# VectorE's work reordered around the second chunk's outputs, and another schedule of heads, look-ups, gates and expert rows

## What was changed

In the mixer, `y_add` is split in `y_sum` (skip term plus PSUM) and `y_gate` (times the gate). At step 37 VectorE now does the state, the carry, the score product, the sum and the two scaled copies of the tokens before the residual and the weight split; the samples' decay moves behind them, and its exponential behind the one of the fourth chunk. In the expert stage heads come every 5 items (6 before) and the second four start at 27 (34), look-ups start at 24 and 54 (29 and 63) and take 7 items (10), gates run from item 65 to 135 (79 to 139), and rows follow another table. The fetches before the first v-item are spread over the items 138 to 142. The full diff:

```diff
--- before.py
+++ after.py
@@ -33,8 +33,8 @@
 NDB = NC
 DT = NP - P
 NIT = 2 * PH + PK
-HEAD_AT = [0, 6, 12, 18, 34, 40, 46, 52]
-LOOK = [29, 63]
+HEAD_AT = [0, 5, 10, 15, 27, 33, 39, 45]
+LOOK = [24, 54]
 QITEM = [n + 2 * s for n in HEAD_AT for s in range(2)]
 UITEM = [m for m in range(NIT) if m not in QITEM]
 GTK = 32
@@ -847,12 +847,12 @@
                 a.preload_act_table(ACT.Exp)
                 exps(0)
                 exps(1)
-                a.wait_ge(S("lss"), 2)
-                a.activation(Ls[:, :, :], Ls[:, :, :], ACT.Exp).then_inc(S("lexp"), 1)
             if n == 37:
                 exps(2)
             if n == 38:
                 exps(3)
+                a.wait_ge(S("lss"), 2)
+                a.activation(Ls[:, :, :], Ls[:, :, :], ACT.Exp).then_inc(S("lexp"), 1)
             if n == 41:
                 a.wait_ge(S("ymm"), NC)
                 a.wait_ge(S("yg"), 2 * NC)
@@ -996,7 +996,7 @@
             v.tensor_tensor(Ls[:, :, :], Ls[:, :, :], am, ALU.subtract).then_inc(S("lss"), 1)
 
         def scores(c):
-            v.wait_ge(S("lexp"), c + 1 if c < 2 else c + 2)
+            v.wait_ge(S("lexp"), c + 1)
             v.wait_ge(S("cbm"), 2)
             l4 = L[c][:, :, :].rearrange("p (g j) l -> p g j l", g=NG)
             v.tensor_tensor(l4, l4, CBm[:, c, :, :].unsqueeze(2).broadcast_to([P, NG, HG, P]), ALU.mult
@@ -1034,7 +1034,7 @@
             v.tensor_tensor(ce[:, c % 2, :, :], ce[:, c % 2, :, :],
                             xs[:, 9:10, chunk(c)].broadcast_to([P, HG, P]), ALU.mult).then_inc(S("cem"), 1)
 
-        def y_add(c):
+        def y_sum(c):
             v.wait_ge(S("ymm"), c + 1)
             v.wait_ge(S("szs"), 2)
             for b in range(2):
@@ -1042,6 +1042,8 @@
                     m = v.scalar_tensor_tensor(out=xs[:, t, chunk(c)], in0=xs[:, t, chunk(c)], scalar=col("d_skip", t),
                                                in1=PS[:, 4 + b, (t % 4) * P:(t % 4 + 1) * P], op0=ALU.mult, op1=ALU.add)
                 m.then_inc(S("yad"), 1)
+
+        def y_gate(c):
             for b in range(2):
                 v.wait_ge(S("yad"), 2 * c + b + 1)
                 v.tensor_tensor(xs[:, 4 * b:4 * b + 4, chunk(c)], xs[:, 4 * b:4 * b + 4, chunk(c)],
@@ -1120,7 +1122,13 @@
                 lo(n + 1)
             if i is not None:
                 conv(i)
-            if 37 <= n <= 40:
+            if n == 37:
+                state_add(0)
+                carry(1)
+                scores(1)
+                y_sum(0)
+                state_in(1)
+            if 38 <= n <= 40:
                 state_add(n - 37)
             if n == 36:
                 state_in(0)
@@ -1132,31 +1140,31 @@
                                     smS[:, q, :].unsqueeze(2).broadcast_to([64, HG, HD]), ALU.mult
                                     ).then_inc(S("xdw"), 1)
             if n == 40:
-                y_add(3)
+                y_sum(3)
+                y_gate(3)
             if OL0 <= p < OS0:
                 lru_add(p - OL0)
             if OL0 <= p and n + 1 < NW:
                 lo(n + 1)
             if n == 36:
                 scores(0)
+            if n == 37:
+                l_min(2)
+                y_gate(0)
                 sample_decay()
-            if n == 37:
-                state_in(1)
-                carry(1)
-                scores(1)
-                y_add(0)
-                l_min(2)
             if n == 38:
                 carry(2)
                 l_min(3)
                 scores(2)
                 state_in(2)
-                y_add(1)
+                y_sum(1)
+                y_gate(1)
             if n == 39:
                 carry(3)
                 scores(3)
                 state_in(3)
-                y_add(2)
+                y_sum(2)
+                y_gate(2)
             if n == 1:
                 v.wait_ge(S("small_in"), 48)
                 v.wait_ge(S("mm"), 1)
@@ -1282,7 +1290,7 @@
                 v.tensor_tensor(BTb[:, :, :], PS[0:64, 6, P:2 * P].unsqueeze(1).broadcast_to([64, NB, P]),
                                 segm[:, :].unsqueeze(2).broadcast_to([64, NB, P]), ALU.mult).then_inc(S("cbm"), 1)
             if n == 39:
-                v.wait_ge(S("lexp"), 3)
+                v.wait_ge(S("lexp"), 5)
                 v.wait_ge(S("cbm"), 4)
                 v.tensor_tensor(Ls[:, :, :], Ls[:, :, :], CBs[:, :].unsqueeze(1).broadcast_to([64, HG, 32]), ALU.mult
                                 ).then_inc(S("lss"), 1)
@@ -1387,9 +1395,9 @@
     acts = nc.dram_tensor("acts", [PK, P, DT], F32, kind="Internal").ap()
     VI = NIT
     NALL = NIT + PK
-    TURN = 77
-    G0 = 79
-    GEND = 139
+    TURN = 63
+    G0 = 65
+    GEND = 135
 
     def need(e, name, v):
 
@@ -1412,7 +1420,7 @@
 
         return range(units_upto(n - 1), units_upto(n))
 
-    ROWS = [(46, 0), (78, 36), (VI - 1, 146), (NALL - 5, 2 * IDC)]
+    ROWS = [(32, 0), (54, 22), (64, 24), (GEND - 1, 154), (GEND + 6, 156), (NIT + 3, 164), (NALL - 5, 2 * IDC)]
 
     def rows_upto(n):
 
@@ -1463,12 +1471,13 @@
                 load_g(1)
             if m < NALL:
                 ring.load(sp, m)
-            if n == GEND:
+            if n == GEND + 3:
                 sp.wait_ge(S("gw0"), 16 * ((NGB + 1) // 2))
                 sp.wait_ge(S("gw1"), 16 * (NGB // 2))
                 load_g(0)
-                for i in range(3):
-                    load_a(i)
+                load_a(0)
+            if n in (GEND + 5, GEND + 7):
+                load_a((n - GEND - 3) // 2)
             g = m - 7 - VI
             if g >= -2 and g % 4 == 2 and g // 4 + 4 < PK // 4:
                 i = g // 4 + 4
@@ -1676,6 +1685,11 @@
             a.wait_ge(S("hfd"), i + 1)
             need(a, "wmm", VI + 4 * (i - 1) if i >= 2 else 0)
             a.copy(Hh[:, i % 2, :, :], Aq[:, i % 3, :, :]).then_inc(S("hhi"), 1)
+
+        def sparse_act(n):
+            if rows_upto(n) >= IDC > rows_upto(n - 1):
+                a.wait_ge(S("sdt"), IDC)
+                a.activation(coef[:, :], dots[:, :], ACT.Gelu_apprx_tanh).then_inc(S("cf"), 1)
 
         def exps(g):
             a.preload_act_table(ACT.Exp)
@@ -1709,6 +1723,7 @@
                 one_hot_act(j)
             for j in units(n):
                 gate_out(j)
+            sparse_act(n)
             if n == NIT - 1:
                 h_hi(0)
         for n in range(NIT, NALL):
@@ -1719,9 +1734,7 @@
             g = n - VI
             if g % 4 == 1 and g // 4 + 1 < PK // 4:
                 h_hi(g // 4 + 1)
-            if rows_upto(n) >= IDC > rows_upto(n - 1):
-                a.wait_ge(S("sdt"), IDC)
-                a.activation(coef[:, :], dots[:, :], ACT.Gelu_apprx_tanh).then_inc(S("cf"), 1)
+            sparse_act(n)
 
     def vector(v):
         v.wait_ge(S("root"), 4)
@@ -1884,7 +1897,6 @@
             v.tensor_scalar(gd[:, 80 * g + 64:80 * g + 80], sm[:, NDB * 64:], gm[:, 1, 16:17], None, ALU.mult).then_inc(tc, one())
             v.wait_ge(tc, ntc[0])
             v.sem_inc(S("idx"), 1)
-            v.sem_inc(S("sx"), 1)
 
         def one_hot_a(j):
             need(v, "gmm", j - 3)
@@ -1930,19 +1942,24 @@
         for n in range(NALL):
             if n + 4 < NALL:
                 ring.lo(v, n + 4)
-            for part in range(6):
-                if head_at(n, 5 + part) is not None:
-                    topk(head_at(n, 5 + part), part)
+            for part, at in enumerate((5, 6, 7, 8, 8, 9)):
+                if head_at(n, at) is not None:
+                    topk(head_at(n, at), part)
             for g in range(2):
                 step = n - LOOK[g]
                 if step == 0:
                     decode(g)
-                if 1 <= step < 9 and step % 2 == 1:
-                    lookup(g, step // 2)
-                if step == 8:
+                if step == 1:
+                    lookup(g, 0)
+                if step == 2:
                     lookup(g, NDB)
-                if step == 9:
+                if step == 3:
                     softmax(g)
+                if 4 <= step < 7:
+                    lookup(g, step - 3)
+                if step == 6:
+                    v.wait_ge(tc, ntc[0])
+                    v.sem_inc(S("sx"), 1)
             if n == 0:
                 v.wait_ge(S("out_s"), 16 * 3)
                 v.wait_ge(S("normed"), 3 * ND)
```

## What the kernel has to compute

```python
def layer(h, p, ssd_h0, ssd_buf, lru_h0, lru_buf, lw):
    xn = rmsnorm(h, lw['norm_mix'])
    proj = xn @ lw['w_in']
    z, xbc, dt, gate, xl = jnp.split(proj, [s1, s2, s3, s4], axis=-1)
    ...
    y, ssd_h = ssd_chunked(xs, dt, a, bm, cm, ssd_h0)
    y = y + lw['d_skip'][:, None] * xs
    y_ssd = rmsnorm(y.reshape(b, l, SSD_WIDTH) * jax.nn.silu(z), lw['norm_ssd'])
    ...
    h = h + jnp.concatenate([y_ssd, y_lru], axis=-1) @ lw['w_out']
    h = h + peer(rmsnorm(h, lw['norm_ffn']), lw['peer_wq'], lw['peer_keys'], lw['peer_u'], lw['peer_v'])
    g = jax.nn.sigmoid(rmsnorm(h, lw['norm_ple_gate']) @ lw['w_ple_gate'])
    h = h + rmsnorm((p @ lw['w_ple_proj']) * g, lw['norm_ple_out'])
    return h, ssd_h, ssd_buf_new, lru_h, lru_buf_new

def ssd_chunked(xs, dt, a, bm, cm, h0):      # chunks of 128 tokens, 16 heads of 64
    ...
    scores = jnp.einsum('bclhn,bcshn->bhcls', ch, bh) * jnp.exp(segsum(da))
    y_diag = jnp.einsum('bhcls,bcshp->bclhp', scores, xdt)
    states = jnp.einsum('bclhn,bhcl,bclhp->bchpn', bh, decay_states, xdt)
    ...
    y_off = jnp.einsum('bclhn,bchpn,bhcl->bclhp', ch, prev_states, jnp.exp(a_cs))

def peer(xn, wq, sub_keys, expert_u, expert_v):   # per block of tokens tb
        qv = (tb @ wq).reshape(n, PEER_HEADS, 2, PEER_HALF)
        s = jnp.einsum('thcd,hckd->thck', qv, sub_keys).astype(jnp.float32)
        s_top, i_top = lax.top_k(s, PEER_TOPK)
        cand = (s_top[:, :, 0, :, None] + s_top[:, :, 1, None, :]).reshape(n, PEER_HEADS, -1)
        ...
        best, pos = lax.top_k(cand, PEER_TOPK)
        g = jax.nn.softmax(best, axis=-1).astype(tb.dtype)
        u = expert_u[idx]
        act = jax.nn.gelu(jnp.einsum('td,thkd->thk', tb, u))
        v = expert_v[idx]
        return jnp.einsum('thk,thkd->td', g * act, v)
```

## The kernel as it stood

| what | value |
|---|---|
| time, median of 3 (range) | 1883.32 us (1883.29 to 1884.43) |
| the profiled execution: its own time, its span | 1884.94 us, 1883.2 us |
| TensorE busy | 1797.4 us (95%) |
| VectorE busy | 1506.5 us (80%) |
| ScalarE busy | 833.5 us (44%) |
| GpSimd busy | 521.9 us (28%) |
| moved by DMA | 462.82 MB, mean 246 GB/s |
| weight split on VectorE (`Rl<-Rw,Rh`) | x272, 1223 ns each |
| gathered row taken in, first half (`ug<-ug,xtok`) | x128, 1219 ns each |
| gathered row taken in, second half (`yacc<-ug,coef,yacc`) | x128, 1286 ns each |

### Profiler output for the unedited kernel

How to read it: one execution, slowest core, us unless ns; L and a number is a source line. 1 busy time by engine, 2 the same in 40 slices (tenths; PEclk the granted TensorE clock), 3 DMA queues, 4 the chain that set the end, 5 groups by cost and what they waited for, 6 DMA issues and landing times.

```text
span 1883.2 us, 29684 instructions
## 1 busy us (share of the span) xinstructions
PE 1797.4 (95%) x11362; PEld 1730.5 (92%) x11362; DVE 1506.5 (80%) x2731; ACT 833.5 (44%) x1200; POOL 521.9 (28%) x415
## 2 busy tenths in 40 slices
PE   7999999997999999999999999699999999999996
PEld 7999976787999999999999999699999989989995
DVE  7758895655678778999999999578888878888777
ACT  5555651323334333347777777233333333333263
POOL 3100210000000002345444444344444534444300
PEclk9999998998999999999999999899999999999998
DMA  4222342133335447789999999999999999999511
GB/s 157 84 68 85 132 129 79 51 125 114 130 115 163 168 145 242 234 314 340 369 366 359 350 356 371 380 371 376 376 373 383 377 390 372 382 347 350 202 57 48
DMA packets 164124, 462.82 MB, mean 246 GB/s; under 512 B 16944, under 2 KB 77040, under 8 KB 161296
## 3 DMA queue, kind: packets, MB, share of 16 engines
q1 hardware_dynamic: 117904, 293.13, 43.2%
q0 software_dynamic: 46080, 167.79, 23.9%
HBM read 405.53 MB, written 55.34 MB: 245 GB/s over the span
## 4 chain that ended last, share of the span: by engine, by line
PE 74%; DVE 11%; DMA 10%; ACT 3%; issue 2%; SPq 0%; POOL 0%; DVEq 0%; ACTq 0%
PE PS L469 13%; PE PS L1537 8%; PE PS L1538 8%; PE PS L1539 8%; DMA Rw<-vn 7%; PE PS L1550 6%; PE PS L1551 6%; PE PS L1552 6%; PE PS L1526 5%; PE PS L1603 5%; PE PS L2109 2%; DVE Hl L1913 1%; DVE Rl L169 1%; DVE ug L1921 1%; PE PS L565 1%
## 5 line engine op out<-in xcount | busy, mean ns | idle before, releaser
L169 DVE TENSOR_TENSOR Rl<-Rw,Rh 128x1024 fp32r<-128x1024 f32 x272 | 332.5, 1223 | 176.0 <-ACT Rh L164 172.5
L164 ACT CAST Rh<-Rw 128x1024 fp32r<-128x1024 f32 x272 | 284.2, 1045 | 385.2 <-PE PS L1552 349.0
L1492 POOL DMA_INDIRECT ug<-un,idxU x160 | 242.8, 1517 | 580.9 <-DVE dots L1921 352.3
L1550 PE MATMUL PS<-Hh,Rh 128*128 128x384 f32 x1024 | 352.6, 344 | 35.9 <-DVE Hl L1913 35.9
L1537 PE MATMUL PS<-Xh,Rh 128*128 128x384 f32 x1016 | 351.2, 346 | 3.8 <-DVE Rl L169 2.8
L1551 PE MATMUL PS<-Hl,Rh 128*128 128x384 f32 x1024 | 349.2, 341 | 0.0
L1552 PE MATMUL PS<-Hh,Rl 128*128 128x384 f32 x1024 | 349.2, 341 | 0.0
L1538 PE MATMUL PS<-Xl,Rh 128*128 128x384 f32 x1016 | 342.3, 337 | 0.0
L1539 PE MATMUL PS<-Xh,Rl 128*128 128x384 f32 x1016 | 341.3, 336 | 0.0
L1492 POOL DMA_INDIRECT ug<-vn,idxU x160 | 232.8, 1455 | 278.1 <-DVE yacc L1926 214.2
L1550 PEld LDWEIGHTS PS<-Hh,Rh 128*128 128x128 f32 x1024 | 195.0, 190 | 45.3 <-issue 45.1
(11 more groups left out here) (432 smaller groups left out, 3124.9 us busy)
## 6 DMA issues: line engine op xcount, KB each, us to landing
Rw<-uw SPq DMA_DIRECT2D x144, 512.0 KB, 4.6
Rw<-vn SPq DMA_DIRECT2D x128, 512.0 KB, 8.0
Wr<-wm SPq DMA_DIRECT2D x51, 512.0 KB, 3.3
acts<-Ab SPq DMA_DIRECT2D x128, 192.0 KB, 5.5
gates<-stg SPq DMA_DIRECT2D x12, 2048.0 KB, 9.8
Gq<-gates SPq DMA_DIRECT2D x16, 1536.0 KB, 12.4
Aq<-acts SPq DMA_DIRECT2D x32, 768.0 KB, 9.1
L<-acsd SPq DMA_DIRECT2D x4, 1024.0 KB, 7.1
```

Source lines behind the costliest of these rows:

```text
L164: a.copy(self.Rh[:, q, :], self.Rw[:, q, :]).then_inc(self.S("rhi"), 1)
L169: v.tensor_tensor(self.Rl[:, q, :], self.Rw[:, q, :], self.Rh[:, q, :].bitcast(F32), ALU.subtract).then_inc(self.S("rlo"), 1)
L1492: p.indirect_dma_start(out=ug[:, r % 4, :], out_offset=None, in_=un if r < IDC else vn, in_offset=bass.IndirectOffsetOnAxis(ap=idxU[:, r % ...
L1550: pe.matmul(out, Rh[:, q, w], hh, start=(g == 0), stop=False)
```

## A guess before measuring

TensorE is busy for 1797 of 1883.2 us, so only its idle time and slow stretches can be won. The terms gave 1883 - 12 - 17 - 9 + 5 = 1850; the forecast was 1852 us, range 1840 to 1868.

## Measured

The edit hardly moved the run time (-0.37%).

The changed kernel takes 1876.66 us (median of 5, 1872.88 to 1877.54) against 1883.72 us before (1883.29 to 1885.02): a ratio of 0.9963, with a 95% interval of 0.9945 to 0.9981. It is 7 us faster (3.6 to 10.4 by the interval), not 31. The profiled execution has a span of 1874.2 us, 9.0 less than that of before.

What follows compares the result with a forecast made beforehand.

Steps and rivals of the forecast that it cites:

- The second chunk's outputs: In the mixer: TensorE's 2.27 us wait before these outputs goes and the clock holds, 2 + 9 + 1 = 12 us won.
- The turn from u-items to v-items: In the expert stage: TensorE's 15.3 us wait for Hl goes, 15 us, and 2 us for the slow clock behind it.
- The v-items: From item 143 on: about 12 fewer expert rows gathered, 6.3 MB or 16 us at the DMA rate, taken as 9 us won.
- The u-items: They take up those 12 rows, about 1.22 us of VectorE each, with heads and look-ups closer: 5 us of new waits.
- strongest way to the other side: VectorE or DMA falls behind through seventy gate items, 0.6 us wait each (42 us), time 1887 us; chance of slower 0.03.

## Looking back

### Why the prediction was wrong, point by point

The main cause of the measured outcome: the mixer's part brings the whole gain, and the expert part brings none. With the mixer's part alone the kernel took 1872.05 us against 1881.38 us (ratio 0.9949, 0.9924 to 0.9973), and with the expert part alone 1883.96 us against 1881.06 us (1.0019, 1.0001 to 1.0038). In the profiled executions the whole change's expert part wins 17.5 us at the turn and in the v-items and loses 21.4 us in the u-items ahead of them; the loss was 19.6 us in a second trace of the same kernel and 14.0 in that of the expert part alone. The prediction's terms add up to 33 us, those of the traces to 9. Of the 24 us between them the u-items make 16.4, the turn 6.4 and the v-items 2.1; the mixer gave 1.0 more than forecast.

**The second chunk's outputs: right, 12 us forecast, 13.0 in the trace, 9.6 in the times of the part alone.** The prediction said that the wait and the slow clock go when VectorE makes what these outputs need ahead of a residual and a weight split. So they do: TensorE's 3.0 us wait is gone, and with it the 23.9 us at a granted clock of 0.50 that began with it. The gain isn't safe: in two of six traces with the new order the clock fell instead at the third chunk's outputs, for 20.5 us behind a wait of 1.05 us, and the expert stage began at 437 to 438 us instead of 427 to 429. The mean granted clock was 0.978 and 0.976 in these two traces and 0.985 to 0.989 in the others. By it 14 of the 37 timed executions of the whole change, of the mixer's part alone and of the change with fewer rows among the gates had that fall (0.982 or less); this is an estimate. If 14 in 37 lose 10 us, the 13.0 of the trace become about 9 in the times (an estimate too), near the 9.6 measured.

**The turn from u-items to v-items: right in kind, too large (17 us forecast, 10.6 measured).** The prediction took away the whole wait of 15.3 us and 2 us of slow clock. The fetches did come in time. But ScalarE's high part of the first activations (`Hh`) stands in its program behind its work for the last u-item, a gelu and a weight's high part (`Rh`), so with this order a chain is left whatever the fetches do (changed kernel, start us, us, what):

```profile
1207.81 0.19 PE PS L1548
...
1208.41 1.04 ACT Rh L164
1209.45 1.38 ACT Hh L1687
1210.85 1.77 DVE Hl L1925
...
1212.76 0.66 PE PS L1559
```

From the start of the last u-matmul to that of the first v-matmul that is 5.11 us, the same to the hundredth in all six traces with this schedule. It was 15.64 us before. The first v-item still runs partly at 0.50: it took 6.6 us, 6.7 before, and 5.6 to 6.7 in the other traces with this schedule, so at most half of the 2 us for the clock was won.

**The v-items: about right (9 us forecast, 6.9 measured).** They hold some twelve rows fewer. When twelve rows were moved there from among the gates, the part from item 152 on took 11.9 us longer; 22 rows moved there from ahead of item 54 took 13.4 us. The kernel before, with as many rows there as in the first of these two, took 7.0 us longer than the changed one, so twelve rows cost 7 to 12 us.

**The u-items: this is the step that failed (5 us charged, 21.4 measured).** The prediction knew that DMA was at share 0.98 and VectorE at 93.7% there, but it saw room in an average and charged 5 us of new waits with no row to size them. What came: 17.0 us of waits where 3.6 us stood before, and four falls of the clock to 0.50 for 3.4 us each, which cost 1.7 us each; before, there was none in the u-items. That is 20.2 of the 21.4 us. They lie in two places, the gate stretch and the look-ups.

- *The gate stretch, 8 to 17 us.* Rows went from 1.69 to 1.86 per item. VectorE runs its program in order, and a one-hot stands behind the rows that come before it. A row that lands late delays the one-hot, and TensorE, which before waited for none, waits 9.1 us in seven places; after two of these the clock falls for 3.4 us each. Waiting for gathered rows cost VectorE 38.7 us, against 14.3 in the corresponding stretch before. With the old density items 64 to 136 took 389.8 us instead of 404.8 and no one-hot was late. Three other traces with the new density took 397.7, 402.9 and 406.9 us. With the rows half as wide and every instruction of VectorE kept, they took 389.8 us too, although VectorE was busier (94.06 against 90.84 of 100 us). So the cause is that rows land too late for their place, not VectorE's work.
- *Why the rows land too late.* A gather landed 8.4 us after its issue in the changed kernel and 8.0 us before (medians, 780 to 1170 us), so it is less that landing grew than that the rows stand closer: there are four buffers, and GpSimd issues a gather only when VectorE has taken in the row four earlier. More buffers weren't tried. DMA moved 361 GB/s at share 0.97 in the changed kernel (900 to 1000 us) and 285 GB/s at 0.82 with the half-wide rows. That full DMA engines alone do it is not shown: with the expert part alone the same stretch ran at share 1.00 and 380 GB/s, and TensorE never stood. The Trainium skill, in "DMA: Bandwidth & Descriptors", section "Where 436 GB/s comes from", gives 435 GB/s as the ceiling of the 16 ports and about 358 GB/s as the core's share of HBM. The trace goes over the second figure (411 GB/s from 1150 to 1160 us) and stays under the first.
- *The look-ups, 11.6 us.* From item 56 to 64 TensorE waits twice: 3.6 us for a gelu, as ScalarE stands for 6.9 us at the second softmax, whose scores VectorE makes late, and 4.3 us for the turns, which are placed three items behind the last look-up. With each wait come 3.4 us at clock 0.50. Without the 22 rows ahead of item 54 the first wait was gone and the second stayed, at 4.0 us. Before, the same work, behind item 64, cost one wait of 0.8 us for a gelu, three for the weight split (2.8 us, the longest 1.4) and no clock.

For the rows the error is one of pricing. The prediction counted twelve rows moved out of the v-items at 9 us (16 us of DMA time, cut down), and the same rows moved into the gate stretch, with heads and look-ups packed closer as well, at 5 us. Moving twelve rows back won 15.0 us in the gate stretch and cost 11.9 us in the v-items, and the time hardly changed (ratio to the kernel before 0.9959, against 0.9963 with the whole change): a trade between two stretches that are both full, with some 3 us left by the traces.

The prediction's strongest way to the other side, that VectorE or DMA can't keep pace through the gate items and costs 42 us, was thus the right mechanism at 8 to 17 us.

What stays open: why the clock falls at the third chunk's outputs in some executions and not in others, and whether later turns alone would remove the 4.3 us wait; that wasn't tried.

### What to carry to other kernels

When work is moved from one full stretch to another, price it by the same rate on both sides; only work moved to where an engine has slack is a gain (here the DMA engines before item 64, at a share of 0.53 to 0.66 in the changed kernel from 550 to 800 us: 22 rows taken out of there won 5.7 us and cost 13.4 us in the v-items). On an engine that runs in order, look at what stands behind a load that can be late: its lateness is paid by the next consumer, and a wait of TensorE can bring a stretch at half the clock with it, as four did here. Before you credit the removal of a whole wait, walk the chain that remains when its last releaser is early.

### What the runs showed of the hardware

- A wait of 1.05 us before the third chunk's outputs was followed by 20.5 us at a granted clock of 0.50 in two traces and by none in four, with the same mixer and the wait the same within 0.01 us.
- A gathered block of 128 rows of 4 KB landed 7.6 us after its issue, and one of 128 half-wide rows 5.2 us (medians over 160), with the DMA engines at share 0.97 and 0.82 between 900 and 1000 us.
- TensorE's waits for one-hots differ between executions of one kernel: 9.1 us in one trace of the change, 7.2 us in another, with 404.8 and 402.9 us for items 64 to 136. With the mixer of before and the same expert stage they were 5.4 us, with 397.7.
